# Moving ScalarE's copy of the attention bias, and a ninth landing buffer

## The diff under test

ACT's `bias` copy stands in the code for `XB7` in place of `ZL14`, ahead of `begin_u(4)` and `begin_u(5)`. The number of places open from the start, `RAW`, is 9 in place of 8. All later groups of places have their numbers moved by one, and each unit's place follows from `place()`; in the first 63 units a place is used again nine units on.

```
-RAW = 8
+RAW = 9
@@ ScalarE's after(kind, i)
-                if (kind, i) == ("ZL", 14):
+                if (kind, i) == ("XB", 7):
                     act.wait_ge(bias_done, 1)
                     activate(bias[:], bank[:, 6, :], ACT.Copy).then_inc(bias_copied, 1)
-                if (kind, i) == ("XB", 7):
                     begin_u(4)
                     begin_u(5)
```

## What the kernel has to compute

```
h = rmsnorm(x, norm_g);  proj = h @ w_in        # q, k, v, f, z_attn, x_lru, z_lru
log_f = log_sigmoid(f + b_f);  c = cumsum(log_f)            # 8 heads
s = q.k / sqrt(128) + c[t] - c[s], causal;  attn = softmax(s) @ v
attn = rmsnorm(attn) * silu(z_attn)
u = causal_depthwise_conv4(x_lru) + conv_b
r, i = sigmoid(u @ w_r + b_r), sigmoid(u @ w_i + b_i)       # block-diagonal, 8 blocks
a = exp(-8 r softplus(-lam));  h_t = a_t h_(t-1) + sqrt(1 - a_t^2) i_t u_t
lru = rmsnorm(h) * silu(z_lru)
out = rmsnorm(x + concat(attn, lru) @ w_out, final_norm_g)
```

## The kernel as it stood

| | us |
|---|---|
| median of 3 runs | 310.59 (310.38 to 311.17) |
| the profiled execution, its own time | 310.75 |
| its span, slowest core (core 5) | 309.0 |
| spans of the 8 cores | 306.2 to 309.0 |
| busy on core 5: PE, DVE, ACT, POOL | 291.5, 149.8, 140.5, 98.5 |
| read from memory | 78.24 MB, 255 GB/s over the span |

### One profiled run, no edit

How to read it: one execution, slowest core, us unless ns; L and a number is a source line. 1 busy time by engine, 2 the same in 40 slices (tenths; PEclk the granted TensorE clock), 3 DMA queues, 4 the chain that set the end, 5 groups by cost and what they waited for, 6 DMA issues and landing times.

```text
span 309.0 us, 4471 instructions; the slowest of 8 cores (306.2 to 309.0 us)
## 1 busy us (share of the span) xinstructions
PE 291.5 (94%) x1750; PEld 201.6 (65%) x1750; DVE 149.8 (48%) x203; ACT 140.5 (45%) x227; POOL 98.5 (32%) x77
## 2 busy tenths in 40 slices
PE   0798999999999999999899999999999999999992
PEld 0575666663676666666467867777835998998371
DVE  0567742337951911379988316693397332120221
ACT  2747463225208332960764468732436643442121
POOL 5157544400261513689215414691000000000010
PEclk9999999999999999999999999999999999999998
DMA  5999857878276385676899969989999999999302
GB/s 104 357 292 328 288 209 274 273 271 271 69 270 201 90 262 198 204 204 205 248 303 348 356 217 302 335 265 344 331 325 282 377 309 336 338 334 317 126 2 68
DMA packets 23685, 79.06 MB, mean 256 GB/s; under 512 B 2800, under 2 KB 3184, under 8 KB 23664
## 3 DMA queue, kind: packets, MB, share of 16 engines
q1 hardware_dynamic: 22912, 77.34, 76.2%
q10 hardware_dynamic: 752, 1.43, 1.8%
HBM read 78.24 MB, written 0.52 MB: 255 GB/s over the span
## 4 chain that ended last, share of the span: by engine, by line
PE 80%; ACT 5%; DMA 5%; DVE 4%; issue 3%; SPq 2%; DVEq 0%; ACTq 0%
PE bank L441 12%; PE bank L443 11%; PE bank L442 11%; PE bank L474 11%; PE bank L728 7%; PE bank L717 5%; DMA raw_ring<-in_XA 5%; PE bank L584 5%; PE bank L628 3%; PE bank L630 3%; PE bank L631 3%; PE bank L596 3%; PE bank L772 2%; ACT r_gate L786 2%; DVE u L1325 2%
## 5 line engine op out<-in xcount | busy, mean ns | idle before, releaser
L441 PE MATMUL bank<-xT,w_hl_ring 128*128 128x512 f32 x128 | 52.1, 407 | 10.7 <-DVE w_hl_ring L1226 9.9
L442 PE MATMUL bank<-xT,w_hl_ring 128*128 128x512 f32 x128 | 50.7, 396 | 0.0
L443 PE MATMUL bank<-xT,w_hl_ring 128*128 128x512 f32 x128 | 50.5, 394 | 0.0
L474 PE MATMUL bank<-raw_ring,own_g 128*64 128x512 f32 x168 | 41.1, 601 | 0.0
L441 PEld LDWEIGHTS bank<-xT,w_hl_ring 128*128 128x128 f32 x128 | 24.5, 191 | 23.9 <-DVE w_hl_ring L1226 9.9
L1111 POOL TENSOR_TENSOR u_hl<-u,u_hl 128x512 fp32r<-128x512 f32 x8 | 16.3, 2038 | 60.8 <-ACT u_hl L786 60.8
L1107 POOL TENSOR_TENSOR sq_sum<-sq_sum,sq 128x512 f32<-128x512 f32 x15 | 25.4, 1690 | 28.9 <-ACT sq L786 27.6
L1208 DVE TENSOR_TENSOR w_hl_ring<-raw_ring,w_hl_ring 128x1024 fp32r<-128x1024 f32 x15 | 18.8, 1252 | 26.7 <-ACT w_hl_ring L786 26.7
L1178 POOL TENSOR_TENSOR y<-y,gain_out 128x512 f32<-128x512 f32 x1 | 1.3, 1270 | 87.0 <-ACT junk L786 87.0
L443 PEld LDWEIGHTS bank<-xT,w_hl_ring 128*128 128x128 f32 x128 | 24.5, 191 | 5.4
L442 PEld LDWEIGHTS bank<-xT,w_hl_ring 128*128 128x128 f32 x128 | 24.5, 191 | 4.7
(11 more groups left out here) (218 smaller groups left out, 558.6 us busy)
## 6 DMA issues: line engine op xcount, KB each, us to landing
raw_ring<-in_Q SPq DMA_DIRECT2D x16, 512.0 KB, 6.7
raw_ring<-in_ZL SPq DMA_DIRECT2D x16, 512.0 KB, 5.8
raw_ring<-in_KT SPq DMA_DIRECT2D x10, 512.0 KB, 10.5
raw_ring<-in_ZA SPq DMA_DIRECT2D x10, 512.0 KB, 9.8
raw_ring<-in_XB SPq DMA_DIRECT2D x8, 512.0 KB, 5.4
raw_last<-in_OA SPq DMA_DIRECT2D x8, 512.0 KB, 19.1
raw_ring<-in_x SPq DMA_DIRECT2D x7, 512.0 KB, 9.2
raw_ring<-in_XA SPq DMA_DIRECT2D x7, 512.0 KB, 9.7
```

The lines of the kernel that those rows point to most:

```text
L441: nc.tensor.matmul(dst, a_hi, b_hi, start=start, stop=False)
L442: nc.tensor.matmul(dst, a_hi, b_lo, start=False, stop=False)
L443: return nc.tensor.matmul(dst, a_lo, b_hi, start=False, stop=stop)
L474: mm = nc.tensor.matmul(bank[rows, b, :], own_g[:, k, :], raw(n)[:, g * S:(g + 1) * S], start=k == 0, stop=k == KC - 1)
```

## Measured

The kernel needs nearly the same time, 0.31% less.

The changed kernel takes 309.83 us (median of 22 runs, 309.14 at the lowest), the kernel before 311.05 us over the 22 runs beside it. The ratio is 0.9969 with a 95% interval of 0.9955 to 0.9982: 0.31% faster, 0.18% to 0.45%.

What follows compares the result with a forecast made beforehand. PE was taken as the bound, busy 291.5 of 309.0 us, so only its waits could be gained. From the median 310.59, 0.8 us for the copy and 0 for the ninth place gave 309.8 us; range 309.0 to 310.9.

Steps and rivals of the forecast that it cites:

- The mechanism: In front of `keys(0)`: PE waits 0.8 us for ACT's `bias` copy, queued behind `begin_u(4)` and `begin_u(5)`, which wait for `norm_x`.
- The size of this term: At `keys(0)`: moving the `bias` copy gains 0.8 us, bounds 0.6 and 0.95.
- the 0.16 us at `turn_keys(0)`: PE's wait at `turn_keys(0)`, expected to stay as it is because all its steps move together.
- 0.1 us to spare for the `zq` copy: In front of `keys(1)`: `zq` ends at 150.14, `keys(0)` leaves PE at 150.25, so the copy fits.
- The cover: On ACT before `begin_u(4)`: the 0.57 us copy fits into 9.74 us of idle time, 0.7 us left, so costs nothing.
- The weights: PE's later loads still land in time; `KT3`, the nearest, keeps 2.9 us after the move, and the gain reaches the end.
- The ninth place: In the ring of loads: `Q1` issued at about 7.5 and not 12.83, gain 0; bounds 0.8 us gained, 1.7 us lost.
- Rival C: At `keys(1)`, `turn_keys(0)` or `(1)`: the wait changes its name, the 0.8 us come back within 5 us, 310.6 us; chance 0.13.
- Rival A: At the start: fuller DMA engines shrink PE's wait for `XA2` by up to 0.8 us, giving 309.0 us; chance 0.12.
- rival B: At the start: `Q1` gets in front of `XA2` and delays it by 0.8 to 1.7 us, up to 311.5 us; chance 0.13.
- my own test: At the start: the prediction is wrong if PE's waits differ by over 0.3 us on most cores.
- A cost of the deeper queue of 1.8 us: In HBM access: slowed from 0.2 to 2 us by the ninth load in flight, the sum would be 311.6 us.

Runs made afterwards that it cites:

- e1: The changed kernel with eight places in place of nine, so only the copy moved against the kernel before: 310.02 us, ratio 0.9964.
- e2: The kernel before with nine places in place of eight, the copy left at `ZL14`: 310.91 us, ratio 0.9993.
- e5: The changed kernel with the `bias` copy made three times, PE and DVE waiting for the last: 162.89 us from L542 to the end, 0.40 more.
- e9: The changed kernel with the `bias` copy made six times: 164.72, 164.79 and 164.99 us from L542 to the end on cores 2 to 4.

## Review

### Why the prediction was right, and where its steps were not

**The mechanism.** The copy was queued behind two instructions that had nothing to do with it, and PE waited for it alone. This held: with the copy moved, in e1 and in the changed kernel, the wait is gone on every core; in e2, without the move, it is back.

**The size of this term.** 0.8 us was taken, bounds 0.6 and 0.95; 0.95 us was measured, the upper bound itself. Two steps of the sum were off. First, I took the gain at `keys(0)` from the listed 0.78 us and added at most 0.07 for the overlap. It is 0.94. The modelled end of the twelve L474, 2.80 us after their start, lies 0.17 us behind the point at which the next instruction starts: 148.89 - 146.26 = 2.63 in the profile after. Second, I left the 0.16 us at `turn_keys(0)` as it was and took nothing off for `keys(1)`, save in the lower bound. The pause moved from the one to the other: 0.24 us lost at `keys(1)`, 0.22 regained at `turn_keys(0)`. That these two cancel was luck.

**`zq` has no slack.** I found 0.1 us to spare for the `zq` copy in front of `keys(1)`. There is none; `keys(1)` waits for it. The step took PE to start where the copy ends, while it starts 0.14 us later, and it had `keys(0)` start 3.79 us after L542 (149.35 - 145.56) and not 3.68. With this, nearly all that is added on ACT behind the cover reaches the end: 0.40 of 0.45 us in e5, and 1.83 to 1.90 of the further 1.89 in e9.

**The cover.** 0.7 us of ACT's idle time were to be left behind the copy; 0.70 are in the row. DVE's `u` and `qk_lo` limited nothing.

**The weights.** On core 5 `ZA1` was issued at 140.34 and `KT3` at 145.31, as forecast. No wait of PE for a landing came up with eight or nine places, and the gain reached the end whole (0.94 at `keys(0)`, 0.95 at the end).

**The ninth place, taken at 0.** This held, by e2 (yardstick 163.40 against 163.44, mean span 307.94 against 307.82) and by e1. `Q1` was issued at 7.83 on core 5. The ring had no shortage before: even with seven places only one wait of 0.2 us for a landing came up.

**The rivals.** Rival C, that the wait only changes its name, happened in small: 0.24 us at `keys(1)`, made up for at `turn_keys(0)`. Rival A and rival B were not found: `XA2`'s waits vary among cores and executions, from 0 to 2.1 us with eight places and from 0 to 2.3 with nine, and the mean span of e2 is that of before. Here my own test was a bad one. I had written that the prediction would be wrong if the waits at the start differed by over 0.3 us on most cores. They did, on six of eight, and yet e1 shows the same waits without the ninth place. I should have asked first how much this wait varies in one kernel; that the eight cores of before lay within 0.8 us had misled me.

The Trainium skill (DMA: Bandwidth & Descriptors, "Latency and other measured facts") puts HBM access at 0.2 us on average and 2 us at high load. A cost of the deeper queue of 1.8 us, the estimate from that page, wasn't seen: e2's mean span lies 0.12 us above that of before.

**The chances.** "No change that can be told" was put at 0.58 and "faster by over 0.3%" at 0.36. The measured 0.31% lies on the border, and its interval on both sides, so the runs don't tell the two apart. The forecast lay 0.14 us on the one side of it, and the 0.15 us by which the copy's term was too small take it there.

### What to carry to other kernels

On an in-order engine, ask of each instruction that another engine waits for when its input was complete: where that is earlier than its start, look at what stands ahead of it in the queue, and whether those instructions wait anyway. Then a move costs nothing, up to the idle time that it fills. Take such gains from the starts of the instructions on PE: a wait listed as 0.78 us was worth 0.94. Measure such a change from a landmark just ahead of it to the end of the span: the gain was plain on each of eight cores (162.39 to 162.94 against 163.28 to 163.54), while the whole time of the profiled executions went up (310.75 to 311.93). A further buffer brought nothing here, as the only waits of PE that go back to a landing are at the start, and their loads were issued no earlier for it; the order of the first loads brought 0.9 us of mean span.

### What the runs showed of the hardware

A wait of PE can cost more than its length. After 1.20 and 0.90 us of waiting on core 1 of e9 the granted clock stood at 0.50, half of 2.4 GHz, from 150 to 152 us, and the stretch to the end was 166.75 us; on core 2, with the same two waits, it stayed at 1.00 and the stretch was 164.72 us:

```profile
150.00:152.00 2.00, 2.00 (x16) 1.06 (x12) 2.00 (x4) 1.92 (x4) 0.00 (x0) 1.00 0.93 315
```

PE had been busy alike on both, 0.89 and 1.08 us of the two stretches of 2 us ahead (146 to 150) on core 1, 0.80 and 1.10 on core 2. On core 5 the clock fell too (0.63, then 0.51), on cores 0, 3 and 4 it didn't. The 2.0 us between cores 1 and 2 is nearly the length of the waits once more. In the changed kernel it fell to 0.60 and 0.55 on core 2 after a wait of 2.2 us, and not on core 3 after one of 2.1:

```profile
26.00:28.00 2.00, 2.00 (x10) 1.67 (x9) 1.11 (x1) 1.61 (x3) 1.76 (x2) 1.00 1.05 340
28.00:30.00 2.00, 2.00 (x10) 1.65 (x10) 2.00 (x3) 1.35 (x3) 1.10 (x1) 1.00 0.99 336
```

What decides it was not found.

PE starts 0.14 us after the end of the ACT instruction that it waits for, in both profiles: `bias` before (150.04 to 150.18), `zq` after (149.86 to 150.00).

A load that is issued later can take that much less to land. `XA2`, issued at 6.88 us in the profile before, took 15.3 us; issued at 12.07 with seven places, it took 8.3.
